# Relative bias spread over 32 units, ten gate slots, and gate weights loaded in two parts, in the recurrence of a hybrid decoder layer

### What is the reference?

```python
h = rms_norm(x, norm_gain)                       # x: (8, 4096, 1024) f32
z = einsum("bsd,de->bse", h, w_in)               # x_lru, g_lru, q, k, v, g_att
xc = causal_depthwise_conv(x_lru, conv_w, conv_b)        # width 4
r  = sigmoid(xc @ w_rg[block] + b_rg); i = sigmoid(xc @ w_ig[block] + b_ig)
a  = exp(-8 * r * softplus(-lam));  u = sqrt(1 - a*a) * (i * xc)
y_lru = scan(h_t = a_t * h_{t-1} + u_t) * silu(g_lru)    # 8 blocks of 128 channels
p1, p2 = softmax(causal(q1 k1^T/8 + bias)), softmax(causal(q2 k2^T/8 + bias))
att = (p1 - lambda * p2) v                       # 8 heads, T5 relative bias
y_att = rms_norm(att, subln_gain) * (1 - lam_init) * silu(g_att)
out = x + concat(y_lru, y_att) @ w_out
```

### Which lines change?

Four edits, all in the recurrence:

1. `bias_in` puts the eight bias tiles at `u` = 20, 24, ..., 48 in place of 24, 26, ..., 38.
2. `NGG` goes from 8 to 10. The space comes from `dgw`, which keeps three blocks (`NDG` = 3) in place of eight; `taps(c)` waits, from block 3 on, for the last convolution of block `c-3`.
3. On GpSimd only `load_wl(0)` stands ahead of the first normalisation. `load_wl(1)` follows it, and behind the second come the gate weights of blocks 0 and 1 alone (`[:, 0:2, :]`). `load_wl(2)` and the gate weights of blocks 2 to 7 are issued at `u` = 3 of GpSimd's loop, behind `normalise(13)`.
4. TensorE's wait for the gate weights moves from ahead of the loop to the gate matmuls: 32 counts for blocks 0 and 1, 64 for the others.

```diff
-NXA, NW1, NAA, NA2, NGG, NHH, NYL, NWL = 4, 6, 6, 8, 8, 3, 3, 3
+NXA, NW1, NAA, NA2, NGG, NHH, NYL, NWL, NDG = 4, 6, 6, 8, 10, 3, 3, 3, 3
...
 def bias_in(u):
-    return (u - 24) // 2 if u in range(24, 40, 2) else None
+    return (u - 20) // 4 if u in range(20, 52, 4) else None
...
-    dgw = sb("dgw", [128, 8, 4, 128], BF16)
+    dgw = sb("dgw", [128, NDG, 4, 128], BF16)
...
         pe.matmul(ps[0:8, 0, 0:384], rbaug[:, :], e1s[:, :], start=True, stop=True).then_inc(s_bmm, 1)
-        pe.wait_ge(d_wgate, 32)
         for u in range(NU + GATE_LAG):
...
                 c = UNITS[n][0]
+                pe.wait_ge(d_wgate, 32 if c < 2 else 64)
                 pe.wait_ge(s_xcb, n + 1)
...
-                    m = pe.matmul(ps[:, n % 2, :], dgw[:, c, j, :], xl[c % 2][:, o:o + TL], start=(j == 0), stop=(j == 3))
+                    m = pe.matmul(ps[:, n % 2, :], dgw[:, c % NDG, j, :], xl[c % 2][:, o:o + TL], start=(j == 0), stop=(j == 3))
...
         def taps(c):
+            if c >= NDG:
+                v.wait_ge(s_pcv, UNIT_AT[(c - NDG, NTG - 1)] + 1)
             for j in range(4):
-                v.tensor_scalar(out=dgw[:, c, j, :], in0=ident, scalar1=col(cvec, CV_CW + c * 4 + j), scalar2=None, op0=ALU.mult).then_inc(s_dgw, 1)
+                v.tensor_scalar(out=dgw[:, c % NDG, j, :], in0=ident, scalar1=col(cvec, CV_CW + c * 4 + j), scalar2=None, op0=ALU.mult).then_inc(s_dgw, 1)
...
         load_wl(0)
+        g.wait_ge(s_mh, 1)
+        normalise(0)
         load_wl(1)
-        g.dma_start(out=wrg[:], in_=wrg_d).then_inc(d_wgate, 16)
-        g.dma_start(out=wig[:], in_=wig_d).then_inc(d_wgate, 16)
-        g.wait_ge(s_mh, 1)
-        for tb in range(6):
+        normalise(1)
+        g.dma_start(out=wrg[:, 0:2, :], in_=wrg_d[:, 0:2, :]).then_inc(d_wgate, 16)
+        g.dma_start(out=wig[:, 0:2, :], in_=wig_d[:, 0:2, :]).then_inc(d_wgate, 16)
+        for tb in range(2, 6):
             normalise(tb)
-        load_wl(2)
         for u in range(NU + GATE_LAG):
...
             if u < 13:
                 normalise(7 + 2 * u)
+            if u == 3:
+                load_wl(2)
+                g.dma_start(out=wrg[:, 2:8, :], in_=wrg_d[:, 2:8, :]).then_inc(d_wgate, 16)
+                g.dma_start(out=wig[:, 2:8, :], in_=wig_d[:, 2:8, :]).then_inc(d_wgate, 16)
```

### What does the profiler show before the change?

The page is one execution under the profiler, slowest core; times in us unless marked ns, Lnnn a source line. Parts: engine busy times, 40 slices in busy tenths (PEclk is TensorE's granted clock), DMA queues, the critical chain, the costliest instruction groups (busy, mean ns, idle before and its releaser), DMA issues.

```text
span 2235.5 us, 63437 instructions; the slowest of 8 cores (2219.9 to 2235.5 us)
## 1 busy us (share of the span) xinstructions
PE 1992.1 (89%) x20370; PEld 1357.0 (61%) x20370; DVE 1236.7 (55%) x3115; ACT 1466.8 (66%) x1813; POOL 590.1 (26%) x991
## 2 busy tenths in 40 slices
PE   5879888867899999999999999999999998898999
PEld 3443333325677777777777777777777775554444
DVE  3567777775566556555656656655655564432111
ACT  3757777761477787777777777778777778673000
POOL 4442112113333323323233333232322323210000
PEclk8979989978999999999999999999999999899999
DMA  8323113002200200110020020020000004313665
GB/s 169 107 88 60 31 29 49 25 27 25 20 7 9 27 7 8 18 18 9 8 26 9 8 27 7 9 27 7 8 8 8 8 8 120 113 55 109 230 225 194
DMA packets 116546, 108.91 MB, mean 49 GB/s; under 512 B 55139, under 2 KB 101644, under 8 KB 116236
## 3 DMA queue, kind: packets, MB, share of 16 engines
q1 hardware_dynamic: 60720, 75.18, 10.9%
q0 software_dynamic: 51248, 15.21, 6.6%
q10 hardware_dynamic: 4268, 14.47, 1.6%
HBM read 86.47 MB, written 33.57 MB: 54 GB/s over the span
## 4 chain that ended last, share of the span: by engine, by line
PE 68%; issue 11%; DVE 11%; ACT 6%; DMA 1%; POOL 1%; DVEq 1%; ACTq 0%; POOLq 0%; SPq 0%
PE ps L592 22%; PE ps L539 14%; PE ps L571 10%; PE ps L633 10%; PE ps L472 7%; ACT pt L744 3%; PE ps L521 2%; DVE accs L936 1%; PE ps L466 1%; DVE hh L860 1%; DMA wig<-w_ig 1%; PE ps L550 1%; DVE ot L948 1%; DVE w L849 1%; DVE junk L956 1%
## 5 line engine op out<-in xcount | busy, mean ns | idle before, releaser
L744 ACT ACTIVATE pt<-ps 128x1024 bf16<-128x1024 f32 (+1 forms) x1088 | 1024.7, 1001 | 279.7 <-PE ps L571 272.3
L592 PE MATMUL ps<-Vb,pt 128*128 128x129 bf16 x8448 | 569.3, 221 | 29.5 <-DVE pt L882 17.6
L592 PEld LDWEIGHTS ps<-Vb,pt 128*128 128x128 bf16 x8448 | 491.5, 98 | 131.4 <-issue 129.5
L539 PE MATMUL ps<-wh,xT 128*128 128x256 bf16 x4096 | 529.3, 275 | 40.7 <-DVE qk L912 19.5
L539 PEld LDWEIGHTS ps<-wh,xT 128*128 128x128 bf16 x4096 | 379.4, 98 | 100.3 <-issue 60.7
L571 PE MATMUL ps<-qk 64*128 64x256 bf16 (+1 forms) x4352 | 353.7, 270 | 60.6 <-ACT pt L744 58.3
L472 PE MATMUL ps<-xT,wl 128*128 128x512 bf16 x1024 | 261.8, 411 | 27.9 <-ACT eb L717 14.3
L571 PEld LDWEIGHTS ps<-qk 64*128 64x128 bf16 x4352 | 157.8, 94 | 204.2 <-issue 166.2
L1070 POOL TENSOR_TENSOR zst<-zst,mh 128x8 f32<-128x8 f32 x128 | 213.7, 1670 | 27.2 <-POOL zst L1066 26.9
L472 PEld LDWEIGHTS ps<-xT,wl 128*128 128x128 bf16 x1024 | 106.3, 105 | 167.5 <-issue 66.9
L912 DVE COPY qk<-ps 128x512 bf16<-128x512 bf16 x128 | 54.2, 423 | 204.1 <-PE ps L550 199.6
(11 more groups left out here) (89 smaller groups left out, 2084.5 us busy)
## 6 DMA issues: line engine op xcount, KB each, us to landing
xa<-x SPq DMA_DIRECT2D x32, 512.0 KB, 4.9
xres<-x SPq DMA_DIRECT2D x32, 512.0 KB, 8.2
out<-ores ACTq DMA_DIRECT2D x27, 512.0 KB, 6.8
mixc<-mixscr SPq DMA_DIRECT2D x6, 2048.0 KB, 11.5
mixscr<-ylb SPq DMA_DIRECT2D x64, 128.0 KB, 1.8
wh<-w_in POOLq DMA_DIRECT2D x32, 256.0 KB, 6.3
mixscr<-yat SPq DMA_DIRECT2D x128, 64.0 KB, 1.6
wl<-w_in POOLq DMA_DIRECT2D x16, 256.0 KB, 6.8
```

The lines of the kernel that those rows point to most:

```text
L539: m = pe.matmul(ps[:, bank, t * 256:(t + 1) * 256], xT[:, k, (2 * p + t) * 128:(2 * p + t + 1) * 128], wh[h % 2][:, k, w0:w0 + 256], start ...
L592: m = pe.matmul(ps[:, 4 + j, c * 129:c * 129 + 129], p_[:, c, o:o + 128], Vb[h % 2][:, 2 * ks + kbl, 0:129], start=(first and kbl == 0 and ...
L744: act.activation(out=pt[g % NPT][:, :, 0:w], in_=ps[:, b:b + 2, 0:w], func=AF.Exp).then_inc(s_exp, 1)
```

### What were the times without the change?

| | |
|---|---|
| median of 3 runs | 2240.42 us (2236.86 to 2393.0) |
| profiled execution | 2237.43 us |
| its span (slowest core, core 1) | 2235.5 us; the eight cores 2219.9 to 2235.5 |
| TensorE matmul busy | 1992.1 us (89%) |
| TensorE weight load | 1357.0 us (61%) |
| ScalarE busy | 1466.8 us (66%) |
| VectorE busy | 1236.7 us (55%) |
| GpSimd busy | 590.1 us (26%) |

### What was expected?

Bound by the slowest core's recurrence, its start idling some 10.5 us for a gate weight. 10.4 - 0.7 + 2.6 + 0 = 12.3 us off 2237.43 gives 2225.1; plus 1.6, 2226.7 us, range 2215 to 2240.

### Did it help?

New time over old: 0.9959, so close to no change.

| | before | after |
|---|---|---|
| median | 2236.49 us (8 runs) | 2227.55 us (2224.42 to 2230.14, 8 runs) |
| spans of the eight cores in the profiled execution | 2219.9 to 2235.5 | 2217.4 to 2227.3 |
| mean of those spans | 2227.2 | 2221.7 |
| first L472, mean of cores | 33.6 | 25.9 |
| first root (`u` = 5), mean | 83.9 | 77.1 |

The ratio is 0.9959, with a 95% interval of 0.9947 to 0.997: 8.9 us by the medians, where the forecast took 12.3 off the profiled execution and came to 2226.7. Two of the eight executions before, at 2393.0 and 2447.5 us, fell into a slower state of the chip, in which the cores of one die or of both show a lower granted clock; the ratios leave such executions out. The direction was right and the time came close; the parts did less well, and this is what the rest is about.

What follows compares the result with a forecast made beforehand.

Steps and rivals of the forecast that it cites:

- The mechanism of the start: Ahead of the first projection: without the wait for gate weights it starts 10.4 us earlier; bounds 3.3 and 10.4.
- so the second ends at 14.6: GpSimd's start: two wl issues end at 12.4, a normalisation takes 2.26, so the second normalisation ends at 14.6 us.
- the issues were to be hidden by the tiles' arrival: GpSimd's start: with the gate issues the fourth normalisation ends at 20.3, 0.3 before the old 20.63, so they cost nothing.
- Data for the start: First x tiles: the eighth lands at about 30.5 us, ahead of its use at 32.3, a margin of 1.8.
- the rival by tiles: Units 0 and 1: tiles arrive at the transfer rate, start gains only 3.3 us, total 2233.8; chance 0.2.
- the 9 that the forecast set as its sign: Units 1 to 6: over 9 us each would mean TensorE kept its low clock, a slower case.
- Unit 3: Four weight issues there take 3.0 us of GpSimd and delay the path by 0.7 us.
- That slack of 2.9 us hides the sharing, and I take nothing for it.: Unit 3's transfers beside tile 16: it lands at 71.9, is squared at 74.77, so sharing costs nothing.
- The bounds of the text: Unit 3's cost: nothing to 3.0 us for GpSimd's issues; up to 4.8 for transfers ahead of tile 16.
- Bias: Recurrence: spreading tiles ahead of roots cuts 5.6 us of longer cycles to 3.0, gaining 2.6; bounds 5.6 to a 2.4 loss.
- Slots: Recurrence: ten slots remove the tanh's 4.1 us wait for ylb but gain nothing; bounds 0 and 4.1.
- slots and spread pay more: Recurrence rival: earlier tanh starts the root earlier and all bias is hidden, 19.4 us off, 2219.6; chance 0.1.

Runs made afterwards that it cites:

- x4: The changed kernel with the first gate weights issued behind the fourth normalisation in place of the second; ratio to the kernel before 0.9954.
- x5: The changed kernel with wl(2) and the gate weights of blocks 2 to 7 issued at unit 13, not 3; first L472 to first root 48.4 us.
- x7: The changed kernel with first gates behind the fourth normalisation and unit 3's issues moved to unit 13; last root at 467.8 us.
- x9: The changed kernel with first gates behind the fourth normalisation and unit 3's issues at unit 13, profiled and timed again; 2224.66 us, ratio 0.9941.
- x10: The changed kernel with the eight bias tiles at units 22, 26, ..., 50, each right behind a root; root at unit 17 to last root 288.5 us.
- x3: The kernel before with ten slots of gg and three of dgw alone; ratio 0.9985.
- x11: The kernel before, unchanged, profiled once more; last root at 479.2 us, root at unit 17 to last root 284.3 us.
- x2: The kernel before with the bias tiles at units 20, 24, ..., 48 alone; ratio 0.9983.
- x6: The changed kernel with load_wl(1) and the first gate weights both issued behind the fourth normalisation; last root at 472.7 us.
- x8: The changed kernel with eight slots of gg in place of ten; root at unit 17 to last root 283.9 us.

### Why was the prediction right, and where it was not?

**The mechanism of the start: right; its size: off by a quarter.** The forecast took 10.4 us; the mean is 7.7, and core 1, from which I forecast, went from 34.06 to 26.03, 8.0. The step that failed is "so the second ends at 14.6". It counted GpSimd's own work and left out that the second normalisation waits for tile 1, whose squares start at 13.6 us (mean) before and 13.4 after. The second scaling therefore ends at 16.9, as before (17.1), not earlier. With that the next step falls too: the issues were to be hidden by the tiles' arrival, but by then tiles 2 and 3 stand ready, and 1.15 us goes on the path (`x4`: 1.1). The last term is L479, which the forecast did not have: L472 stands behind it. On core 1 the account closes: the last `xT` ends at 25.52 in place of 23.57, 0.8 for the later tile 1 and 1.15 for the issues, and L472 follows 0.5 behind it where the forecast allowed 0.1. In means over the cores the last `xT` ended at 24.3 before, so the most there was to gain was 33.6 - 24.3 = 9.3; less 1.15 for the issues and 0.45 by which L472 stands behind the last `xT` makes 7.7. L479 took 0.81 us on six of the eight cores before and 1.45 on the other two; in the changed kernel it took 1.45 on six. Why is open. So 1.1 of the missing 2.7 us comes from reading one core for eight, whose tiles were among the earliest.

**Data for the start: right.** Units 0 and 1 found their tiles, and the rival by tiles did not come: 7.7 is well above its 3.3. The slow matmuls of the start did not stay either: on core 5 the second projection already takes 1.89 us for eight in place of 3.50. The granted clock of the trace reads 1.00 in both stretches, so the level is told here by the durations alone, 0.44 and 0.24 us a matmul. Units 1 to 4 last 7.5 to 8.3 us from tanh to tanh, below the 9 that the forecast set as its sign.

```profile
25.44 3.50 PE L472 MATMUL ps<-xT,wl 128*128 128x512 bf16 x8
...
29.65 1.89 PE L472 MATMUL ps<-xT,wl 128*128 128x512 bf16 x8
```

**Unit 3: the failed step is "That slack of 2.9 us hides the sharing, and I take nothing for it."** The forecast was 0.7, measured are 2.9. GpSimd's part came as worked out, 0.64. The sharing was put on tile 16, and it met tile 17, the next: on core 1 that one took 12.3 - 3.9 = 8.4 us longer. The sum of transfers gave 3.5 x 2.2 = 7.7 for this, which was near. Tile 17's own slack covered most of it: ScalarE was free for it at 73.55 - 2.61 = 70.94, and without the burst it would have landed at about 73.5 - 8.4 = 65.1. That is 5.8 us of slack, and 8.4 - 5.8 = 2.6 came through on core 1, 2.1 in the mean of this kernel's cores. I had asked only the tile that is issued with the transfers, and not the one behind it, while transfers that take 11 to 15 us to land touch both. The bounds of the text, 3.0 for GpSimd and 4.8 for the transfers, hold both parts; the values taken, 0.7 and nothing, did not.

**An error in the other direction covered it.** Without the issues at `u` = 3, the way from the first L472 to the first root is 48.2 us, against 49.9 in the four kernels with the old order (50.3, 50.1, 49.4, 49.8). So the new order is 1.7 us shorter there, which the forecast did not have. What comes of it is 1.7 - 2.9 = -1.2, near the forecast's -0.7, for other reasons. Of the 1.7, 1.5 stand ahead of the tanh of unit 2, which comes 20.0 us behind the first L472 in the old order and 18.5 without the issues at `u` = 3. There ScalarE waits for tile 8 in the old order, 2.7 us in the mean of four profiles, and at most 0.1 in `x5`, `x7` and `x9`. Timeline of the kernel before, core 5, where it waits longest:

```profile
48.25 1.06 ACT L667 ACTIVATE sqj<-xa 128x1024 bf16<-128x1024 f32 x1 [6.34 <-DMA xa<-x]
```

In the old order `wl(2)` is issued just ahead of tile 8. On core 5 its two transfers take 9.2 us to land (median) and tile 8 10.9; on core 1 it is 5.3 and 4.9, and ScalarE waits 0.2. So they meet as the issues of `u` = 3 and tile 17 do. That this makes up the 1.7 was not tried.

**Bias: right in mechanism, 1.8 in place of 2.6.** No L472 waits for `eb`, and the price of a tile ahead of a root is 24.02 - 23.60 = 0.42 on core 1, the 0.4 that the forecast read from one cycle. `x10` confirms the larger price behind a root: 0.6 more each, as the forecast had it (1.0 against 0.4). Four tiles moved from there give 2.4; the measured 1.8 is within what one kernel's two profiles differ by. The reading that the price of the old place is not the 14.3 us of waits but the longer cycles held: eight such waits of 23.6 us in all made the stretch only 4.7 longer.

**Slots: right.** With ten slots all but 0.4 us of the wait for `ylb` is gone and the stretch is no shorter (`x3`); what the last cycle shows is 0.3 us. The rival "slots and spread pay more" is ruled out.

**The end.** The last root is 8.9 us earlier (mean), near the 7.7 - 1.2 + 1.8 = 8.3 of the parts. The mean span is 5.6 shorter, the slowest core's 8.2 and the median 8.9. From the last root to the end the mean over the cores is 1746.4 us before and 1749.7 after, so 3.3 us seem to be given back. But the other profiles lie on both sides of that: 1748.2, 1748.7 and 1751.4 with the old order of transfers (`x11`, `x2`, `x3`), and 1747.7 to 1750.1 with the new. The means of the two groups are 1748.7 and 1749.2. So one for one holds within 0.5 us between the groups, and between two single profiles only to some 3. What makes these stages differ from profile to profile is open. The slowest core gained more than the mean, 8.2 against 5.6, as the cores lie within 9.9 us in place of 15.6. The forecast put such a shift into the range and not into the sum.

So 2227.55 against 2226.7 is closer than the steps were, by luck: two errors met. The gain was taken 12.3 - 8.9 = 3.4 us too large. And the base was too high: I put the 12.3 against 2237.43 + 1.6 = 2239.0, while the median of eight runs of the kernel before is 2236.49, 2.5 lower.

### What carries over to other kernels?

Before an issue is called hidden, find the event that the chain really waits for in the old trace: a late arrival hides an issue only if the issue stands ahead of it in its queue. Behind the arrival the next pieces are already waiting, and the issue is paid in full. A burst of transfers issued in the middle of a stream must be set against every tile that is issued until the burst has landed, and against that tile's own slack; issue it after the stream, if its data is needed late. And read a mark on all cores before taking its distance to a neighbour from one.

### What did the runs show of the hardware?

Tile 1's squares start at 13.2 to 13.8 us, mean of the cores, in all thirteen profiles, whether six transfers of GpSimd's queue were in flight or two. Why the tile does not come sooner stays open.

Four transfers of GpSimd's queue (3.5 times 512 KB read) beside SyncE's stream lengthened one 512 KB tile from 3.9 to 12.3 us on core 1, which for that tile is 2.4 us per 512 KB. The next two tiles took 4.3 and 3.0 us longer as well, and the tile issued with the first of the four 0.7.

With ten slots and the bias tiles ahead of the roots the late cycles repeat to 0.01 us in the mean of the cores, 24.09, 24.09, 23.72, 23.49, 23.57 and 23.73 us from the sixth cycle behind `u` = 17 on, in the changed kernel, `x4`, `x5`, `x6`, `x7` and `x9` alike. With eight slots (`x2`, `x8`) they differ by up to 0.3. With tiles behind roots they differ from core to core and from one profile of the same kernel to the next, by 2.1 us over the stretch. So a single pair of profiles can show a gain of that size, or none, for the same edit.
